# Another order for the delta rule's scores, solve and recurrence and the page steps between them

### What does this kernel compute?

```python
def stick_breaking_attention(q, k, v, bias, q_offset):
    # z_ts = q_t.k_s/sqrt(D) + b_h, A[t,s] = sigmoid(z_ts) * prod_{s<j<t} (1 - sigmoid(z_tj))
    ...
        log_1m = jnp.where(mask, jax.nn.log_sigmoid(-z), 0.0)
        log_rest = lax.cumsum(log_1m, axis=3, reverse=True) - log_1m
        a = jnp.where(mask, jnp.exp(jax.nn.log_sigmoid(z) + log_rest), 0.0)
        return jnp.einsum('nhqs,nshd->nqhd', a, vf)
...
def gated_delta_rule(q, k, v, g, beta, state):
    ...
    m = jnp.where(strict, jnp.einsum('nhcid,nhcjd->nhcij', k_beta, k) * decay, 0.0)
    t_inv = lax.linalg.triangular_solve(m + eye, jnp.broadcast_to(eye, m.shape),
                                        left_side=True, lower=True, unit_diagonal=True)
    u = t_inv @ (v * beta[..., None])
    w = t_inv @ (k_beta * jnp.exp(g_cum)[..., None])
    qk = jnp.where(causal, jnp.einsum('nhcid,nhcjd->nhcij', q, k) * decay, 0.0)

    def step(s, xs):
        q_c, k_c, u_c, w_c, qk_c, g_c = xs
        v_new = u_c - w_c @ s
        o_c = (q_c * jnp.exp(g_c)[..., None]) @ s + qk_c @ v_new
        g_last = g_c[..., -1:]
        s = s * jnp.exp(g_last)[..., None] + jnp.einsum(
            'nhck,nhcv->nhkv', k_c * jnp.exp(g_last - g_c)[..., None], v_new)
        return s, o_c
```

### What does the change do?

The list STEPS gets another order. The scores of the first nine list entries (the sample and group 0) come without page steps between them; a tenth entry's scores and one page step follow, and then the solve begins. In the solve, every fourth column brings one chunk's scores and every odd column one page step: 15 for 31. The recurrence begins without page steps; four stand ahead of half32 of the first prompt chunk, and the other 65 are spread evenly from there to the end. GpSimd's solve of group 1 begins after it has issued page group 7 instead of 10, with eleven columns after each page group instead of eight. No instruction's operands change.

```diff
--- before.py
+++ after.py
@@ -965,8 +965,8 @@
         page_steps += [("p_turn", x)] if x < NPG else []
         page_steps += [("p_apply", x - 1)]
 
-    EARLY, AHEAD = GROUP + 3, 2
-    SOLVE_AFTER = 10
+    EARLY = GROUP + 1
+    SOLVE_AFTER, SOLVE_COLUMNS = 7, 11
     STEPS = [("decay", ORDER[0])]
 
     def score_steps(i):
@@ -975,14 +975,14 @@
 
     for i in range(EARLY):
         STEPS += score_steps(i)
-        if i >= AHEAD:
-            STEPS.append(page_steps.pop(0))
+    STEPS += score_steps(EARLY) + [page_steps.pop(0)]
     STEPS.append(("solve_new", 0))
     for c in range(BLK - 1):
         STEPS.append(("solve", c))
-        if c % 4 == 3 and EARLY + c // 4 < ALL:
-            STEPS += score_steps(EARLY + c // 4)
-        STEPS.append(page_steps.pop(0))
+        if c % 4 == 0 and EARLY + 1 + c // 4 < ALL:
+            STEPS += score_steps(EARLY + 1 + c // 4)
+        elif c % 2:
+            STEPS.append(page_steps.pop(0))
     STEPS += [("turn_k", SAMPLE), ("turn_v", SAMPLE)]
     rest = []
     for i, j in enumerate(ORDER):
@@ -990,11 +990,16 @@
         rest += [("old0", j)] + ([("join64", j)] if i else []) + [("old1", j)] + now("turn_k") + [("v_new0", j)] + now("half32")
         rest += [("v_new1", j)] + now("turn_v") + now("join32") + [("update0", j), ("update1", j)] + now("half64")
         rest += [("norm_out", j), ("turn_out", j)] if has_out(j) else []
-    npages = len(page_steps)
+    first = rest.index(("half32", 0))
     for n, step in enumerate(rest):
+        if step == ("half32", 0):
+            STEPS += [page_steps.pop(0) for _ in range(4)]
+            npages = len(page_steps)
         STEPS.append(step)
-        while page_steps and (npages - len(page_steps)) * len(rest) < (n + 1) * npages:
+        while n >= first and page_steps and (
+                (npages - len(page_steps)) * (len(rest) - first) < (n + 1 - first) * npages):
             STEPS.append(page_steps.pop(0))
+    assert not page_steps
 
     def count(*steps):
 
@@ -1311,7 +1316,7 @@
                 if n == SOLVE_AFTER:
                     pool.wait_ge(block_in[1], 16)
                 if n >= SOLVE_AFTER:
-                    solve_on(8)
+                    solve_on(SOLVE_COLUMNS)
 
         @block.tensor
         def _(pe):
```

### What did one profiled run look like?

How to read it: one execution, slowest core, us unless ns; L and a number is a source line. 1 busy time by engine, 2 the same in 40 slices (tenths; PEclk the granted TensorE clock), 3 DMA queues, 4 the chain that set the end, 5 groups by cost and what they waited for, 6 DMA issues and landing times. The chain is left out here.

```text
span 1269.7 us, 18837 instructions; the slowest of 8 cores (1249.4 to 1269.7 us)
## 1 busy us (share of the span) xinstructions
PE 1025.7 (81%) x7172; PEld 884.6 (70%) x7172; DVE 622.5 (49%) x1393; ACT 524.1 (41%) x1030; POOL 214.0 (17%) x234
## 2 busy tenths in 40 slices
PE   0999799977999999189897295865879986489996
PEld 0899799977898989044443283644668776489996
DVE  3876111122655454288885445542424443357663
ACT  4443101131555444378785152332334443344443
POOL 3442000002221210000000414246542210000000
PEclk9999899998999999689999597887979998689999
DMA  6453211342021210470000658583557530734551
GB/s 151 99 128 92 84 50 71 110 157 83 27 95 51 92 67 5 136 231 1 9 1 11 172 126 245 200 254 117 168 173 225 160 92 24 249 132 166 168 165 36
DMA packets 128684, 146.82 MB, mean 116 GB/s; under 512 B 49058, under 2 KB 101298, under 8 KB 127058
## 3 DMA queue, kind: packets, MB, share of 16 engines
q1 hardware_dynamic: 113954, 94.36, 25.9%
q0 software_dynamic: 11520, 40.93, 9.6%
q10 hardware_dynamic: 3120, 10.32, 2.2%
HBM read 120.49 MB, written 25.09 MB: 115 GB/s over the span
## 5 line engine op out<-in xcount | busy, mean ns | idle before, releaser
L273 PE MATMUL projg_acc<-xh,projg_w_hi 128*128 128x412 f32 (+2 forms) x352 | 123.7, 351 | 10.8 <-POOL projg_w_lo L307 10.8
L275 PE MATMUL projg_acc<-xh,projg_w_lo 128*128 128x412 f32 (+2 forms) x352 | 121.7, 346 | 0.0
L274 PE MATMUL projg_acc<-xl,projg_w_hi 128*128 128x412 f32 (+2 forms) x352 | 121.6, 346 | 0.0
L273 PE MATMUL proj_acc<-xh,proj_w_hi 128*128 128x412 f32 (+2 forms) x256 | 84.9, 332 | 11.7 <-DVE proj_w_lo L307 11.7
L307 POOL TENSOR_TENSOR projg_w_lo<-projg_w_raw,projg_w_hi 128x1024 fp32r<-128x1024 f32 x12 | 37.9, 3161 | 321.6 <-ACT projg_w_hi L303 321.6
L1267 POOL DMA_INDIRECT gdn_kvp<-in_pool,gdn_index x64 | 61.0, 953 | 144.3 <-PE gdn_pout L1383 126.5
L275 PE MATMUL proj_acc<-xh,proj_w_lo 128*128 128x412 f32 (+2 forms) x256 | 84.7, 331 | 0.0
L274 PE MATMUL proj_acc<-xl,proj_w_hi 128*128 128x412 f32 (+2 forms) x256 | 84.7, 331 | 0.0
L237 PE MATMUL rows_acc<-rows_hi,xh 128*128 128x260 f32 x272 | 78.8, 290 | 0.4 <-DVE rows_lo L250 0.4
L273 PE MATMUL finish_acc<-finish_xn_hi,finish_w_hi 128*128 128x272 f32 x256 | 75.0, 293 | 4.9 <-DVE finish_xn_lo L1976 4.9
L239 PE MATMUL rows_acc<-rows_lo,xh 128*128 128x260 f32 x272 | 77.5, 285 | 0.0
(11 more groups left out here) (305 smaller groups left out, 2519.8 us busy)
## 6 DMA issues: line engine op xcount, KB each, us to landing
finish_w_raw<-in_w_finish SPq DMA_DIRECT2D x48, 512.0 KB, 3.6
tmp_gdn_kv<-projg_y ACTq DMA_DIRECT2D x8, 1028.0 KB, 5.2
proj_w_raw<-in_w_proj SPq DMA_DIRECT2D x16, 512.0 KB, 5.0
gdn_kv<-tmp_gdn_kv SPq DMA_DIRECT2D x16, 512.0 KB, 7.1
rows_x<-in_x SPq DMA_DIRECT2D x15, 512.0 KB, 4.6
projg_w_raw<-in_w_gdn SPq DMA_DIRECT2D x12, 512.0 KB, 3.7
out_vb<-rows_out SPq DMA_DIRECT2D x16, 260.0 KB, 4.8
out_k<-proj_out SPq DMA_DIRECT2D x4, 1028.0 KB, 4.8
```

The costliest lines, as they stand in the source:

```text
L273: pe.matmul(out, w_hi(c), x_hi(c), start=(c == 0), stop=False)
L274: pe.matmul(out, w_hi(c), x_lo(c), start=False, stop=False)
L275: mm = pe.matmul(out, w_lo(c), x_hi(c), start=False, stop=(c == KC - 1))
```

### How fast was the old version?

| what | us |
|---|---|
| median of 3 runs | 1280.39 (1273.34 to 1295.39) |
| the profiled execution's own time | 1271.51 |
| its span, slowest core (core 2) | 1269.7 |
| spans of the eight cores | 1249.4 to 1269.7 |
| TensorE busy in the span | 1025.7 (81%) |
| VectorE busy | 622.5 (49%) |
| ScalarE busy | 524.1 (41%) |
| GpSimd busy | 214.0 (17%) |

### What was predicted before the run?

It took no single engine as the bound: step order first, then VectorE's solve columns with page steps, TensorE at the end. 1280 - 31 + 18 = 1267 us, 1246 to 1288 in 8 of 10 cases.

### What happened to the run time?

The edit cost 1.1% of the run time.

| what | before | after |
|---|---|---|
| median of 20 runs each, us | 1280.0 | 1292.73 |
| ratio to the kernel before, 95% interval | | 1.0107 [1.0078, 1.0136] |
| the profiled execution's own time, us | 1271.51 | 1289.53 |
| spans of the eight cores, us | 1249.4 to 1269.7 | 1275.3 to 1287.8 |
| TensorE / VectorE / ScalarE / GpSimd busy on the slowest core, us | 1025.7 / 622.5 / 524.1 / 214.0 | 1021.3 / 619.4 / 522.8 / 212.4 |

The kernel became slower by 1.07%, about 14 us. The engines are as busy as before, within 5 us each, so no work was added: it is waiting that grew.

A forecast was written before the change was run, and what follows sets the result against it.

The forecast's parts named there:

- The earlier start of the recurrence: Ahead of the recurrence: solve begins 8 to 12 us sooner and runs 18 to 23 shorter; 31 us gained.
- The price of 24 moved page steps: In the recurrence: six more page groups cost TensorE 26 us, 8 absorbed in waits, 18 us paid back.
- the hole at the head of the recurrence: TensorE's waits early in the recurrence, where four page steps now stand; 8 us of moved work taken as absorbed.
- The 6.6 us of score matmuls: TensorE's time in one kind of page matmul, read as five page groups' and used for the 26 us.
- the last 80 us: End of the stage: TensorE fully busy, 19.91 of 20 us from 1000 us on, so nothing more is absorbed.
- GpSimd's solve: GpSimd solving eleven columns at a time beside its page loads: counted as costing nothing.
- the three terms: Earlier recurrence start, 31 us saved; moved page steps, 18 us paid back; GpSimd's solve, nothing counted.
- strongest way to the other side: GpSimd's eleven columns delay page loads; three TensorE waits, 15 us, ending near 1290 us; no separate chance given.

### Why was the prediction wrong?

- **The main cause.** GpSimd has two jobs in the stretch behind VectorE's solve: it solves the second group of blocks, 31 columns, and it issues every page load. The changed order puts 28 page steps for 16 into that stretch. TensorE then waited 39.5 us for pages (10.0, 17.2 and 12.3 us at the starts of three page groups), where it had waited 8.9 us, because the loads were issued 13, 31 and 31 us after their buffers were free. With 30 of these columns left out, the changed kernel takes 1256.35 us for 1292.73, ratio 0.980 [0.972, 0.989] to the kernel before, while the kernel before without them is at 0.998 [0.994, 1.001]. In the changed kernel TensorE's page waits in the stretch fall from 36.3 to 3.8 us by it, as means over the cores. So the order itself is a gain of some 22 us (10 to 34 by the two intervals), and GpSimd's columns turn it into a loss of 14.

- **The earlier start of the recurrence** (predicted 26 to 35 us, 31 taken): right, and a little more, 36.2 us in these two profiles and 36 to 41 with two further profiles of each front. The solve began 8.1 us sooner, for 8 to 12 predicted, and took 47.2 us for 69.9 (50 to 55 was expected), a saving of 22.7 for 18 to 23. The other 5.2 us are ScalarE's: its copy of the solved blocks had come 5.8 us after the last column, behind instructions of a page step and of the first decay factors (844.98 to 849.04 us on core 2), and comes 0.6 us after it now.

- **The price of 24 moved page steps** (26 us if all is on the path, 8 us of it absorbed, 18 taken): the 26 were right or a little low, the 8 were not. Without GpSimd's columns, the two orders differ by 99.9 - 84.1 = 15.8 us in the first part of the recurrence and 136.0 - 125.0 = 11.0 us in the rest, 26.8 us together. Nothing was absorbed, since the hole at the head of the recurrence, which four page steps were to fill, grew as they came. From ScalarE's copy of the solved blocks to TensorE's first use of them it took 24.9 us for 16.8, as SyncE stored the blocks 14.6 us behind the start of that copy and not 4.3, after the other transfers that its program has in front. TensorE's wait for the solved blocks fell from 12.3 to 1.7 us, but 8.8 us of waiting for keys and values and 6.0 for the sample's block are in front of it. This is read from the timelines; no run moved the store. Two readings behind the estimate were off as well. The 6.6 us of score matmuls were those of four page groups and not five. And the last 80 us are not TensorE's to the end: it was busy 19.91 of every 20 us from 1000 to 1040 us, but 25.8 of 37 us from there to 1077.

- **GpSimd's solve** ("I count nothing for it"): this is the step that failed. It cost the changed order 39.6 us in the first part of the recurrence, for 13.0 us in the order before: 26.6 us more. The sum of the three terms is -36.2 + 26.8 + 26.6 = +17.2 us, and the stage got 17.3 us longer. The terms come from the same four profiles, so this sum closes almost by itself. How far each can be trusted is seen when cores 0 to 3 alone are taken in all four: then the moved steps cost 31.9 us and GpSimd's solve 23.9 us. The prediction named this very mechanism as its strongest way to the other side, with three page waits, and the three came; but it put them at 15 us for 30.6 more than before, thought in the burst's size rather than in GpSimd's whole time, and gave the case too small a chance. The numbers were in the profile before: a load every 25 us while GpSimd solved (857.54, 883.82, 908.49), against the 14 us a group that the prediction itself had worked out for the new order. That the time stayed within 2%, as forecast, is the balance of these three terms and not the forecast's sum.

- **Not the burst.** With GpSimd solving eleven columns behind each page load instead of eight, the old order came to 1.002 [0.998, 1.007]. With all 31 behind one load, the new order had one wait of 38.6 us instead of three and took 1.016 [1.006, 1.025].

- **The clock.** TensorE's waits cost a little more than their length. From 900 to 920 us it was busy 5.57 us at a granted clock of 0.57, and the eight score matmuls that follow each wait take 1.94 us for 1.06. This is a result of the waits, since with the columns left out the same window shows 19.43 us busy at 1.00 (core 3).

- **How long a load takes.** The Trainium skill, "Perfetto Trace Analysis", section "DMA Instruction — SWDGE (GPSIMD)", says of transfers that GpSimd issues that the profiler's end is when the descriptors are made, not when the data has moved. The trace agrees that the data lands later: the load issued at 874.25 us shows 0.97 us, the last of its group's four ends at 878.96, and TensorE could start on that group at 884.87.

- **Left open.** Whether the order would keep its 22 us with group 1 solved elsewhere wasn't tried; the runs only leave the arithmetic out. With the new front (scores first, page steps later) but all 31 page steps back in the solve, the kernel was at 1.013, and at 0.994 with the columns left out too. That says where this loss comes from, but not why the solve there is as long as before. Nor did a run move SyncE's store of the solved blocks forward.

### What carries over to other kernels?

When work is moved to another stretch, look at what every engine does there, and above all at the one that issues the moved work's loads: count how often it can issue, from the distance of its issues while it is busy, and compare that with how often the new order asks. An engine at 17% of the span can be the limit of 70 us of it. If its idle time before a load ends by "issue" and not by the one who frees the buffer, the load is late, and any faster order will wait there.

### What did the runs show of the hardware?

- After page loads, GpSimd's first product takes 0.26 to 0.75 us, but the subtraction behind it, which has a drain before it, starts 5.4 to 5.6 us after the product's end in the changed kernel (core 4), and 3.4 to 7.6 us in the one before (core 2); between two columns with no load ahead the gap is at most 0.25 us. So each burst had a price of some 5 us beside its columns: from the first column to the next load, 31 columns in one burst took 50.8 us (853.2 to 904.0, core 3), and in three bursts 20.3 + 24.6 + 17.2 = 62.1 us (core 4). What the drain waits for the profile doesn't show.
- The same columns take a median of 659 and 587 ns on GpSimd and 502 and 359 ns on VectorE (core 4 after), 1.3 and 1.6 times as long. The Trainium skill, "GPSIMD Engine Reference", section "4.1 Engine selection", puts two-input elementwise work on GpSimd at about twice VectorE's time; for these sizes the trace says less, and the trace decides.
